# State-space products and modulation sums in output halves, kernels of four groups side by side, and a respread order of the state-space steps

## The chip, the cores and the metric

The kernel runs as one program on one core of a Trainium2 chip. The metric is the device time of one execution in microseconds. The kernel before took 1229.03 us (median of three executions, 1228.1 to 1229.23).

## What is computed

A trunk of two layers over 512 tokens of width 1024, batch 1, all in float32. Each layer is one gated mixer:

```python
mod = silu(c) @ ada_w + ada_b                 # shift, scale, gate
h = rms_norm(x, norm_g) * (1 + scale) + shift
proj = h @ w_in                               # 8008 columns, split among three branches
ya = hgrn2_mixer(...) * silu(hg_g)            # A: gated linear recurrence, 4 heads of 128
yb = dsa_mixer(...) * silu(at_g)              # B: indexer, top-128 keys a query, softmax attention
yc = s5_mixer(...) * silu(s5_g)               # C: complex diagonal state space, then a GLU
merged = sum over branches of sigmoid(merge_g) * (y_branch @ w_branch)
x = x + gate * (merged @ w_out)
```

The change is in branch C and in `mod`. Branch C splits its 512 channels into 32 groups of 16, each with a complex state of 64 (128 real numbers). Per group it drives the states from the inputs, `bu = bbar @ u`, runs `x_t = abar * x_(t-1) + bu_t` over the 512 tokens, and reads `y = c_re @ x_re - c_im @ x_im + d * u`, then a gelu and a gated linear unit (GLU).

## The kernel before, in words

**Dense work.** Each weight matrix is read in chunks of 128 rows x 4 x 256 columns (0.5 MB). A chunk passes through four slots `raw` (SyncE's DMA, line 639), is rounded into a high part by ScalarE (line 762) and left with a low part by GpSimd (lines 728 and 729), and TensorE makes of each product three: high x high, high x low and low x high (`three`, lines 1695 to 1697). Most chunks (`cm` steps) are 8 weight tiles by 512 tokens, so 24 matmuls of 128x512.

**Order.** The list that `schedule()` returns is the order of everything. Every engine walks the same list and does its own share of each step, in that order and no other. SyncE does so too, with all weight DMAs up to three chunks ahead sent before a step's own DMAs. A step of the list that makes an engine wait holds all of that engine's later steps. Helpers name the steps: `cm(name, j, half)` is one chunk of a dense product (`ag`, `sg`: the gate paths; `mg`: the merge gates; `wb`: the branch products), `s5(j, part)` a part of state-space quarter j, `tab(j, part)` its tables on VectorE, `gelu(k, part)` the gelu of quarter k, `fetch` / `more` / `rows` the modulation work, `load(kind, j)` one DMA on SyncE's queue.

**A state-space quarter** is eight groups, its tokens as 64 chunks of 8. All its products are plain float32 and each such matmul shows in the trace as two instructions.
- Tables: `tab(j, 0)` makes `wmat` (lines 1165 to 1167), `tab(j, 1)` makes `ca` (the same lines), `tab(j, 2)` the angles (lines 1194 to 1198), and ScalarE their sine and cosine at `tab(j, 3)`.
- `s5(j, 1)`: eight kernel products, 128x16 weights by 128 columns (line 1943), each to its own 128 columns of rows 0 to 15 in two banks; ScalarE copies them to `kt` (line 974). Then eight transposes of `wmat` to `wt` (line 1950). Of `kt`, eight small DMAs (`mtin`, line 683) build the block matrix `mt`.
- `s5(j, 2)`: eight products of 128x128 weights `wt` by 64 columns of inputs `u` (line 1958). VectorE turns them (lines 1210 and 1211).
- `s5(j, 5)`: one swap product of 128x128 by 512 (line 1963); VectorE subtracts, scans (line 1225) and turns (lines 1219 to 1227). `s5(j, 3)`: a second swap (line 1968), and VectorE adds it (line 1232).
- `s5(j, 4)`: for each group `mt` by `u` (line 1976) and, added to it, `ca` by the earlier states (line 1977), 128x128 weights by 64 and 63 columns. ScalarE copies the result (line 984), `ysave` writes it to memory (line 687), `yback` reads it back by channels (line 691).

**Modulation.** `fetch` asks for one chunk of `ada_w` (line 662) into one of three slots. The slots share memory with `mt` and `u`, so that the first fetch of a layer stands behind `ysave` of quarter 3. `more` sums its four row blocks on VectorE (lines 1298, 1304 and, for every second chunk, 1311). `rows` (step `adm`) is TensorE's share: after every second `more` it sums 128 partitions by two matmuls of 128x128 weights by one column (line 1758), and waits for the counter `ada_used` of the `more` steps:

```python
pe.wait_ge(ada_used, i + 1)
```

with `i + 1` equal to 2 for the first `rows` of a layer: its first two `more` must be done. There are 16 such steps in all. At the start of the program four steps `ad1` (line 1746) do the same for the first columns, with eight instructions each.

In the order before, the state-space steps of quarters 0 to 3 stand among 12 dense chunks (from `s5(0, 1)` to `s5(3, 4)`), and the first `rows` of a layer comes five dense chunks behind `s5(3, 4)`.

**Blocks of 64 and 32 columns** exist already in branch A: line 1878 writes 64x64 blocks to rows 0 to 63 and 64 to 127 of a bank in turn, line 1889 blocks of 32x32 to four row positions in turn, and line 1883 blocks of 32x32 to rows at 0 and 64 in turn.

## Time and profile before

| | |
|---|---|
| median of the executions | 1229.03 us |
| profiled execution | 1228.53 us, span 1226.6 us |
| TensorE busy | 1198.1 us of the span |
| VectorE busy | 885.9 us |
| ScalarE busy | 507.7 us |
| GpSimd busy | 478.7 us |
| granted TensorE clock | 0.998 |

The span runs from the first instruction to the last. An engine counts as busy while an instruction of it runs; matmuls overlap, each record lasting longer than the distance to the next, so what a row of matmuls costs is read from the starts of its neighbours. Idle time in front of an instruction is put down to what released it.

### The profile page before, as it was taken

Reading aid. Unit: us, or ns where it says so; the run is one execution under the profiler, and the core shown is the slowest. Engines: PE = TensorE matmul, PEld = TensorE weight load, DVE = VectorE, ACT = ScalarE, POOL = GpSimd, SP = SyncE. Lnnn points to the kernel's source line nnn. Section 1 sums busy time; section 2 is a strip of 40 time slices with the busy share of each in tenths; the row PEclk is TensorE's granted clock in tenths of the full one; section 3 lists DMA queues with packets and bytes.
Section 4 is the critical chain, followed back from the end, with each engine's and each line's share of the span. In section 5 each row is a group of like instructions: output and inputs, shape, how many; then the busy total and the mean of one; then the engine's idle time right before and its main releaser. Section 6 shows DMA issues by size and latency. Waiting matters only on the chain.

```text
span 1226.6 us, 18651 instructions
## 1 busy us (share of the span) xinstructions
PE 1198.1 (98%) x7300; PEld 955.2 (78%) x7300; DVE 885.9 (72%) x1467; ACT 507.7 (41%) x840; POOL 478.7 (39%) x336
## 2 busy tenths in 40 slices
PE   7999999999999999999999999999999999999998
PEld 4787777887788788888868777778777788888887
DVE  5796789857488776977947588887746777687252
ACT  5355324754443343342343632366453444234331
POOL 0143332253363234545415333323435352255551
PEclk9999999999999999999999999999999999999999
DMA  9442221132322435464615212212313322465322
GB/s 353 163 171 76 63 83 53 52 124 66 103 71 77 130 88 180 169 252 150 229 51 172 87 55 68 87 52 69 120 52 112 88 68 87 132 225 207 92 80 69
DMA packets 63447, 141.81 MB, mean 116 GB/s; under 512 B 29440, under 2 KB 31744, under 8 KB 62592
## 3 DMA queue, kind: packets, MB, share of 16 engines
q1 hardware_dynamic: 54016, 137.48, 34.4%
q10 hardware_dynamic: 9344, 3.15, 1.0%
q8 instruction: 58, 0.95, 0.3%
q14 instruction: 29, 0.24, 0.1%
HBM read 127.76 MB, written 10.49 MB: 113 GB/s over the span
## 4 chain that ended last, share of the span: by engine, by line
PE 90%; DVE 5%; ACT 1%; DMA 1%; SPq 1%; issue 1%; POOL 0%; ACTq 0%; DVEq 0%
PE bank L1695 24%; PE bank L1697 24%; PE bank L1696 24%; PE bank L1837 2%; PE bank L1847 1%; PE bank L1861 1%; PE bank L1943 1%; PE bank L1958 1%; PE bank L1889 1%; PE bank L1976 1%; PE bank L1977 1%; PE bank L1706 1%; DVE arena L1484 1%; DMA arena<-in_wada 1%; PE bank L1854 1%
## 5 line engine op out<-in xcount | busy, mean ns | idle before, releaser
L728 POOL TENSOR_TENSOR w_lo<-raw,w_hi 128x512 fp32r<-128x512 f32 (+1 forms) x166 | 237.5, 1431 | 727.2 <-ACT w_hi L762 727.0
L1695 PE MATMUL bank<-h_hi,w_hi 128*128 128x512 f32 x896 | 361.8, 404 | 4.7 <-ACT arena L839 2.6
L1697 PE MATMUL bank<-h_hi,w_lo 128*128 128x512 f32 x896 | 349.3, 390 | 0.0
L1696 PE MATMUL bank<-h_lo,w_hi 128*128 128x512 f32 x896 | 349.0, 389 | 0.0
L762 ACT ACTIVATE w_hi<-raw 128x1024 fp32r<-128x1024 f32 (+2 forms) x170 | 178.7, 1054 | 222.0 <-PE bank L1697 180.6
L729 POOL TENSOR_TENSOR w_lo<-raw,w_hi 128x512 fp32r<-128x512 f32 (+2 forms) x166 | 248.8, 1499 | 0.0
L1695 PEld LDWEIGHTS bank<-h_hi,w_hi 128*128 128x128 f32 x896 | 168.3, 188 | 48.8 <-issue 13.0
L1696 PEld LDWEIGHTS bank<-h_lo,w_hi 128*128 128x128 f32 x896 | 168.3, 188 | 38.2 <-issue 4.8
L1697 PEld LDWEIGHTS bank<-h_hi,w_lo 128*128 128x128 f32 x896 | 168.2, 188 | 35.8
L1695 PE MATMUL bank<-w_hi,h_hi 128*128 128x512 f32 (+1 forms) x256 | 97.2, 380 | 3.4 <-issue 1.5
L1696 PE MATMUL bank<-w_lo,h_hi 128*128 128x512 f32 (+1 forms) x256 | 94.9, 371 | 0.0
L1697 PE MATMUL bank<-w_hi,h_lo 128*128 128x512 f32 (+1 forms) x256 | 94.8, 370 | 0.0
L1695 PE MATMUL bank<-y_hi,w_hi 128*128 128x512 f32 x224 | 91.3, 408 | 0.0
L1697 PE MATMUL bank<-y_hi,w_lo 128*128 128x512 f32 x224 | 87.3, 390 | 0.0
L1696 PE MATMUL bank<-y_lo,w_hi 128*128 128x512 f32 x224 | 87.2, 389 | 0.0
L1695 PEld LDWEIGHTS bank<-w_hi,h_hi 128*128 128x128 f32 x256 | 48.0, 188 | 15.4 <-issue 6.4
L1697 PEld LDWEIGHTS bank<-w_hi,h_lo 128*128 128x128 f32 x256 | 48.1, 188 | 7.8
L1696 PEld LDWEIGHTS bank<-w_lo,h_hi 128*128 128x128 f32 x256 | 48.1, 188 | 6.9
L1429 DVE MATCH_REPLACE8 arena<-stat,arena 128x384 f32<-128x384 f32 (+2 forms) x96 | 51.6, 543 | 0.0
L1406 DVE SCALAR_TENSOR_TENSOR arena<-arena 128x256 f32<-128x256 f32 (+2 forms) x42 | 33.3, 792 | 24.2 <-ACT arena L861 21.6
L1426 DVE MAX8 stat<-arena 128x8 f32<-128x384 f32 (+2 forms) x96 | 50.1, 550 | 0.5
L1696 PEld LDWEIGHTS bank<-y_lo,w_hi 128*128 128x128 f32 x224 | 42.1, 188 | 10.2 <-issue 1.9
(291 smaller groups left out, 1774.6 us busy)
## 6 DMA issues: line engine op xcount, KB each, us to landing
raw<-in_wfull SPq DMA_DIRECT2D x170, 512.0 KB, 3.7
arena<-in_wada SPq DMA_DIRECT2D x48, 512.0 KB, 4.2
x_scratch<-xm SPq DMA_DIRECT2D x2, 2048.0 KB, 8.8
arena<-x_scratch SPq DMA_DIRECT2D x2, 2048.0 KB, 9.1
arena<-in_x SPq DMA_DIRECT2D x4, 512.0 KB, 7.0
arena<-in_s5m SPq DMA_DIRECT2D x2, 1024.0 KB, 6.3
u_scratch<-arena ACTq DMA_DIRECT2D x4, 512.0 KB, 4.3
arena<-u_scratch SPq DMA_DIRECT2D x8, 256.0 KB, 3.9
```

Source lines behind the costliest of these rows:

```text
L728: nc.gpsimd.tensor_tensor(lo[:, :half], raw_chunk(n)[:, :half], hi[:, :half].bitcast(F32), ALU.subtract)
L729: nc.gpsimd.tensor_tensor(lo[:, half:], raw_chunk(n)[:, half:], hi[:, half:].bitcast(F32), ALU.subtract).then_inc(lo_done, 1)
L762: nc.scalar.activation(chunk_view(n, w_hi[:, m % SPLIT_SLOTS]), raw_chunk(n), ACT.Copy).then_inc(hi_done, 1)
L1406: v.scalar_tensor_tensor(acc, rl[:, n % 2, 0:keys], w_h, acc, ALU.mult, ALU.add).then_inc(rl_used, 1)
L1426: found.append(mark(v.max(top, wk if r else acc)))
L1429: replaced[b] = mark(v.match_replace(wk, top, wk if r else acc, TAKEN))
L1484: return v.tensor_tensor(qk, qk, ends.broadcast_to([P, 2, S // m, m]), ALU.mult)
L1695: mm(out_, a_hi, b_hi, start=first, stop=False)
L1696: mm(out_, a_hi, b_lo, start=False, stop=False)
L1697: return mm(out_, a_lo, b_hi, start=False, stop=last)
L1706: ins = mm(dst[0:1, at:at + NCOL], cs[:, 2, k:k + 1], tiles[k // KC][:, k % KC], start=k == 0, stop=k == ND - 1)
L1837: mm(dst[:, 0:(b + 1) * P], iq_t[ps, h // 2, b * P:(b + 1) * P], ik_t[ps, 0:(b + 1) * P], start=True, stop=True).then_inc(full((step, 0)), 1)
```

## The change

Five edits:
1. The kernel products of a quarter take 32 weight columns instead of 16 (the 16 behind are the next group's and are not read) and go to rows 0, 32, 64 and 96 of one bank in turn; ScalarE copies them in four copies of 16 x 256 instead of two of 16 x 512. A quarter uses one bank fewer, and `mtin` waits for that one.
2. Each product of `s5(j, 2)` and `s5(j, 4)` is made twice, with 64 weight columns, to rows 0 to 63 and 64 to 127.
3. The same for the modulation sums `ad1` and `adm`.
4. The order: the state-space steps from `s5(0, 1)` to `s5(3, 4)` now stand among 16 dense chunks, four a quarter, with a chunk between part 2 and part 5 of every quarter; `uin` of quarters 2 and 3 is asked for earlier.
5. With that, the fetches of a layer all stand behind `s5(3, 4)`, and the first `rows` one dense chunk behind it.

```diff
@@ -162,17 +162,18 @@
         steps += cm("ag", 0) + load("uin", 0) + [("s5u", l, 1)] + gate("ag", 0, 0) + s5(0, 1) + tab(0, 3) + tab(1, 0)
-        steps += cm("ag", 1, 0) + s5(0, 2, 5) + load("mtin", 0, 0) + tab(1, 1, 2, 3) + gate("ag", 0, 1) + cm("ag", 1, 1)
-        steps += cm("mg1", 0, 0) + gate("ag", 1, 0, 1) + s5(0, 3) + cm("mg1", 0, 1) + load("mtin", 0, 1) + load("uin", 1) + load("mtin", 1, 0)
-        steps += s5(1, 1) + load("mtin", 1, 1) + load("ysave", 0) + tab(2, 0) + s5(0, 4) + load("yback", 0) + s5(1, 2) + tab(2, 1)
-        steps += cm("wb1", 0) + s5(1, 5) + cm("mg1", 1, 0) + s5(2, 1) + s5(1, 3) + tab(2, 2) + load("mtin", 2, 0) + tab(2, 3)
-        steps += load("mtin", 2, 1) + tab(3, 0) + cm("mg1", 1, 1) + s5(1, 4) + load("uin", 2) + load("uin", 3) + s5(2, 2, 5) + tab(3, 1)
-        steps += load("ysave", 1) + cm("wb1", 1) + gelu(0, 0) + cm("mg1", 2, 0) + s5(2, 3) + s5(3, 1) + load("ysave", 2) + tab(3, 2, 3)
-        steps += load("yback", 1) + s5(2, 4) + s5(3, 2) + load("mtin", 3, 0) + gelu(0, 1) + cm("mg1", 2, 1) + s5(3, 5) + load("mtin", 3, 1)
-        steps += gelu(1, 0) + gelu(2, 0) + cm("wb1", 2) + s5(3, 3) + cm("mg1", 3, 0) + load("yback", 2) + gelu(1, 1) + load("ysave", 3)
-        steps += fetch(2) + gelu(2, 1) + fetch(1) + s5(3, 4) + more(1) + cm("mg1", 3, 1) + cm("wb1", 3) + load("yback", 3) + more(1)
-        steps += cm("sg", 0) + gelu(0, 2) + gelu(1, 2) + cm("sg", 1, 0) + fetch(2) + gelu(3, 0) + more(1) + rows(1) + gelu(0, 3) + gelu(1, 3)
-        steps += more(1) + gelu(2, 2, 3) + cm("sg", 1, 1) + gelu(3, 1, 2) + more(1) + cm("mg2", 0, 0) + gelu(3, 3) + more(1) + fetch(1)
+        steps += cm("ag", 1, 0) + s5(0, 2) + load("mtin", 0, 0) + tab(1, 1) + gate("ag", 0, 1) + cm("ag", 1, 1) + s5(0, 5)
+        steps += load("mtin", 0, 1) + load("uin", 1) + cm("mg1", 0, 0) + gate("ag", 1, 0, 1) + s5(0, 3) + s5(1, 1) + tab(1, 2, 3)
+        steps += cm("mg1", 0, 1) + s5(0, 4) + load("uin", 2) + load("mtin", 1, 0) + s5(1, 2) + load("ysave", 0) + tab(2, 0)
+        steps += cm("wb1", 0) + s5(1, 5) + load("mtin", 1, 1) + load("yback", 0) + tab(2, 1) + cm("mg1", 1, 0) + cm("mg1", 1, 1)
+        steps += s5(1, 3) + s5(2, 1) + tab(2, 2, 3) + load("mtin", 2, 0) + cm("wb1", 1) + s5(1, 4) + load("uin", 3) + load("ysave", 1)
+        steps += s5(2, 2) + load("mtin", 2, 1) + cm("mg1", 2, 0) + s5(2, 5) + tab(3, 0) + load("yback", 1) + cm("mg1", 2, 1) + s5(2, 3)
+        steps += gelu(0, 0) + tab(3, 1) + cm("wb1", 2) + s5(2, 4) + load("ysave", 2) + tab(3, 2, 3) + gelu(0, 1) + cm("mg1", 3, 0)
+        steps += s5(3, 1) + load("yback", 2) + load("mtin", 3, 0) + gelu(1, 0) + cm("mg1", 3, 1) + s5(3, 2) + load("mtin", 3, 1)
+        steps += gelu(1, 1) + cm("wb1", 3) + s5(3, 5) + gelu(2, 0) + cm("sg", 0, 0) + s5(3, 3) + gelu(0, 2) + gelu(2, 1) + cm("sg", 0, 1)
+        steps += s5(3, 4) + load("ysave", 3) + gelu(0, 3) + gelu(1, 2) + fetch(3) + load("yback", 3) + more(1) + fetch(1) + cm("sg", 1, 0) + more(1)
+        steps += gelu(1, 3) + fetch(1) + more(1) + rows(1) + fetch(1) + gelu(3, 0) + gelu(2, 2) + more(1) + cm("sg", 1, 1) + gelu(2, 3) + gelu(3, 1, 2)
+        steps += more(1) + cm("mg2", 0, 0) + gelu(3, 3) + more(1)
         steps += cm("mg2", 0, 1) + fetch(1) + more(2) + fetch(1) + cm("mg2", 1, 0) + rows(1) + cm("mg2", 1, 1) + fetch(1) + first_gates()
@@ -334,7 +335,7 @@
-    "s5": lambda s: ((), (0, 1, 2, 3), (4,), (6,), (7,), (5,))[s[3]],
+    "s5": lambda s: ((), (0, 2, 3), (4,), (6,), (7,), (5,))[s[3]],
 }
@@ -346,6 +347,9 @@
 NPOW = CH + 1
+COL_HALF = P // 2
+HALVES = (slice(0, 64), slice(64, 128))
+KT_ROWS = 32
 HB = P // 2
@@ -463,6 +467,7 @@
         par = region(S5_0 + 2048, 4, G, GC)
+        par_flat = region(S5_0 + 2048, 4 * G * GC)
         y_cm = region(S5_0 + 4096, NW, S)
@@ -675,7 +680,6 @@
                         wait_read(sp, (key, 0))
-                        wait_read(sp, (key, 1))
                         sp.wait_ge(mt_clear, l + 1)
@@ -966,14 +970,15 @@
                     if part == 1:
-                        for q in range(2):
-                            src = wait_full(act, (key, q))
-                            if q == 0 and (l or j):
-                                act.wait_ge(mt_in, 16 * CH * (NW * l + j))
-                            nc.scalar.activation(kt[0:GC, 4 * q:4 * q + 4],
-                                                 src[0:GC].rearrange("p (a b) -> p a b", a=4),
-                                                 ACT.Copy).then_inc(read((key, q)), 1)
+                        src = wait_full(act, (key, 0))
+                        if l or j:
+                            act.wait_ge(mt_in, 16 * CH * (NW * l + j))
+                        for at in range(4):
+                            ins = nc.scalar.activation(
+                                kt[0:GC, at:QG:4],
+                                src[KT_ROWS * at:KT_ROWS * at + GC, 0:2 * P].rearrange("p (q b) -> p q b", q=2), ACT.Copy)
+                        ins.then_inc(read((key, 0)), 1)
                         for q in range(2):
@@ -1743,8 +1748,10 @@
                         for kh in range(2):
-                            last = mm(dst[:, ct:ct + 1], ad_in[4 * b + 2 + kh][:, 0, ct * P:(ct + 1) * P], ones[:, 0:1],
-                                      start=kh == 0, stop=kh == 1)
+                            for low in (0, COL_HALF):
+                                at = ct * P + low
+                                last = mm(dst[low:low + COL_HALF, ct:ct + 1], ad_in[4 * b + 2 + kh][:, 0, at:at + COL_HALF],
+                                          ones[:, 0:1], start=kh == 0, stop=kh == 1)
                     last.then_inc(full((step, 0)), 1)
@@ -1755,8 +1762,10 @@
                     for ct in range(2):
-                        last = mm(bank[BANKS.uses[key][0]][:, c - 1 + ct:c + ct], ada[:, i // 2 % 2, ct * P:(ct + 1) * P],
-                                  ones[:, 0:1], start=True, stop=True)
+                        for low in (0, COL_HALF):
+                            at = ct * P + low
+                            last = mm(bank[BANKS.uses[key][0]][low:low + COL_HALF, c - 1 + ct:c + ct],
+                                      ada[:, i // 2 % 2, at:at + COL_HALF], ones[:, 0:1], start=True, stop=True)
                     last.then_inc(ada_mm, 1)
@@ -1937,12 +1946,13 @@
                         pe.wait_ge(s5_w, q_no + 1)
-                        for q in range(2):
-                            dst = wait_free(pe, (key, q))
-                            for g in range(4):
-                                last = mm(dst[0:GC, g * P:(g + 1) * P], par[:, 0, QG * j + 4 * q + g],
-                                          ca[:, 4 * q + g, 0:CH].rearrange("p m c -> p (m c)"), start=True, stop=True)
-                            last.then_inc(full((key, q)), 1)
+                        dst = wait_free(pe, (key, 0))
+                        for g in range(QG):
+                            at, q = KT_ROWS * (g % 4), g // 4
+                            first = GC * (QG * j + g)
+                            last = mm(dst[at:at + KT_ROWS, q * P:(q + 1) * P], par_flat[:, first:first + KT_ROWS],
+                                      ca[:, g, 0:CH].rearrange("p m c -> p (m c)"), start=True, stop=True)
+                        last.then_inc(full((key, 0)), 1)
                         pe.wait_ge(wm_ready, q_no + 1)
@@ -1955,7 +1965,8 @@
                         for g in range(QG):
-                            last = mm(dst[:, g * NCH:(g + 1) * NCH], wt[:, g], u_j[:, g], start=True, stop=True)
+                            for ps in HALVES:
+                                last = mm(dst[ps, g * NCH:(g + 1) * NCH], wt[:, g, ps], u_j[:, g], start=True, stop=True)
                         last.then_inc(full((key, 4)), 1)
@@ -1973,9 +1984,12 @@
                             a_ = g * NCH
-                            mm(dst[:, a_:a_ + NCH], mt[:, g], u_j[:, g], start=True, stop=False)
-                            last = mm(dst[:, a_ + 1:a_ + NCH], ca[:, g, 1:NPOW].rearrange("p m c -> p (m c)"),
-                                      zz[:, g, 0:NCH - 1], start=False, stop=True)
+                            by_out = ca[:, g, 1:NPOW].rearrange("p m c -> p (m c)")
+                            for ps in HALVES:
+                                mm(dst[ps, a_:a_ + NCH], mt[:, g, ps], u_j[:, g], start=True, stop=False)
+                            for ps in HALVES:
+                                last = mm(dst[ps, a_ + 1:a_ + NCH], by_out[:, ps],
+                                          zz[:, g, 0:NCH - 1], start=False, stop=True)
                         last.then_inc(full((key, 7)), 1)
...
                     j, h = step[1], step[2]

```

## Rows read from the trace of the kernel before

**Rows 1.** The page, part 1: busy time, share of span, instructions.

```profile
PE 1198.1 (98%) x7300; PEld 955.2 (78%) x7300; DVE 885.9 (72%) x1467; ACT 507.7 (41%) x840; POOL 478.7 (39%) x336
```

**Rows 2.** The page, part 4: the chain that ended last, by engine.

```profile
PE 90%; DVE 5%; ACT 1%; DMA 1%; SPq 1%; issue 1%; POOL 0%; ACTq 0%; DVEq 0%
```

**Rows 3.** Waits of TensorE's own: total us, times, longest us.

```profile
PE bank L1963 <- DVE arena L1210: 3.4, 4, 0.9
...
PE bank L1958 <- DMA arena<-u_scratch: 0.5, 1, 0.5
```

**Rows 4.** Timeline, TensorE, kernel products: start, us, line, count [idle before].

```profile
358.29 0.39 PE L1697 MATMUL bank<-h_hi,w_lo 128*128 128x512 f32 x1
358.60 1.92 PE L1943 MATMUL bank<-arena 128*16 128x128 f32 x16
360.45 1.09 PE L1950 MATMUL bank<-cst,arena 128*128 128x128 f32 x8
...
361.62 0.40 PE L1696 MATMUL bank<-h_lo,w_hi 128*128 128x512 f32 x1
```

**Rows 5.** Timeline, TensorE, branch A: 32 columns to two row positions.

```profile
176.02 0.39 PE L1696 MATMUL bank<-w_lo,h_hi 128*128 128x512 f32 x1
176.25 0.39 PE L1697 MATMUL bank<-w_hi,h_lo 128*128 128x512 f32 x1
176.56 0.70 PE L1883 MATMUL bank<-arena 128*32 128x32 f32 x32
...
177.53 0.39 PE L1696 MATMUL bank<-w_lo,h_hi 128*128 128x512 f32 x1
```

**Rows 6.** Timeline and groups by form, TensorE, branch A: 64 columns; 32 columns.

```profile
182.86 0.69 PE L1878 MATMUL bank<-arena 128*64 128x64 f32 x16
...
L1889 PE MATMUL bank<-arena 128*32 128x32 f32 x1536 | 18.6, 199 | 1.9 <-ACT arena L861 1.7
```

**Rows 7.** Timeline, TensorE, parts 2 and 5 of quarter 0.

```profile
366.88 1.89 PE L1958 MATMUL bank<-arena 128*128 128x64 f32 x16
369.63 1.12 PE L1963 MATMUL bank<-arena,cst 128*128 128x512 f32 x2 [0.85 <-DVE arena L1210]
...
370.83 0.40 PE L1696 MATMUL bank<-h_lo,w_hi 128*128 128x512 f32 x1
```

**Rows 8.** Timeline, TensorE, part 4 of quarter 3, first and last.

```profile
463.45 0.41 PE L1976 MATMUL bank<-arena 128*128 128x64 f32 x2
...
467.33 0.39 PE L1696 MATMUL bank<-h_lo,w_hi 128*128 128x512 f32 x1
```

**Rows 9.** Timeline, TensorE, first modulation sum of layer 0.

```profile
494.11 0.39 PE L1697 MATMUL bank<-h_hi,w_lo 128*128 128x512 f32 x1
494.33 0.50 PE L1758 MATMUL bank<-cst,ada 128*128 128x1 f32 x4
...
495.01 0.39 PE L1696 MATMUL bank<-h_lo,w_hi 128*128 128x512 f32 x1
```

**Rows 10.** Timeline, SyncE, behind part 4 of quarter 3; ScalarE's copy, by form.

```profile
469.16 0.33 SPq L687 DMA_DIRECT2D y_scratch<-arena  x1
469.53 1.39 SPq L662 DMA_DIRECT2D arena<-in_wada  x3
...
L984 ACT ACTIVATE arena<-bank 128x512 f32<-128x512 f32 x4 | 2.3, 585 | 2.5 <-PE bank L1977 2.5
```

**Rows 11.** Timeline, VectorE, first two modulation steps of layer 0.

```profile
473.66 0.35 DVE L1298 TENSOR_SCALAR ada<-arena,cs 128x256 f32<-128x256 f32 x1 [5.68 <-DMA arena<-in_wada]
...
474.20 0.48 DVE L1304 SCALAR_TENSOR_TENSOR ada<-arena,cs,ada 128x256 f32<-128x256 f32 x1
...
482.13 1.51 DVE L1304 SCALAR_TENSOR_TENSOR ada<-arena,cs,ada 128x256 f32<-128x256 f32 x1
...
487.98 0.42 DVE L1311 TENSOR_TENSOR ada<-ada,arena 128x256 f32<-128x256 f32 x1
```

**Rows 12.** Busy time by windows: length, then PE, PEld, DVE, ACT, POOL.

```profile
358.60:467.20 108.60, 106.38 (x594) 87.86 (x594) 85.39 (x91) 44.44 (x64) 39.69 (x26) 1.00 0.35 91
```

## The prediction

> **What bounds the kernel now.** I read the page's busy times first: TensorE works 1198.1 us of a span of 1226.6 us, and no other engine passes 72% [rows 1]. The chain that ended last lies 90% on TensorE [rows 2]. So a microsecond less on TensorE is a microsecond less of the whole, as long as nothing else arrives later than it does now. Its own waits came next: in the part that the change touches there are five, four of them before the swap product (3.4 us together) and one before the first product of quarter 2 in layer 0 (0.5 us) [rows 3]. Then I took the timeline around each product that is changed, since busy times of short matmuls overlap and say little. As price of a stretch I take the distance between the starts of chunk matmuls on both sides of it, less 0.23 us for each chunk matmul in between, which is their usual distance (176.02 to 176.25) [rows 5].
>
> **Kernel products.** The stretch of kernel products and transposes costs 361.62 - 358.29 - 2 x 0.23 = 2.87 us. The eight transposes run (1.09 - 0.27) / 7 = 0.117 us apart, where 0.27 us is the length of one record: about 0.87 us. That leaves 2.00 us for 16 kernel instructions, which are (1.92 - 0.27) / 15 = 0.11 us apart [rows 4]. What do they cost in four row positions? Branch A shows it: 1536 instructions of 32 columns to four positions keep TensorE busy for 18.6 us, 12 ns each, though one lasts 199 ns [rows 6]; 32 instructions to two positions cost 177.53 - 176.25 - 2 x 0.23 = 0.82 us, of which the matmuls (spread over 0.70 - 0.20 = 0.50 us) leave 0.31 us for going into blocks and back out [rows 5]. The moving side here is 128 columns, 0.11 us an instruction, so four side by side take 0.11 us: 16 instructions are 4 x 0.112 = 0.45, plus 0.31, 0.76 us. **Saved: 2.00 - 0.76 = 1.24 us**, eight times. If only two went side by side it would be 0.79; if none, 0.
>
> **Products in halves.** 16 instructions of 64 columns in two positions take 0.69 us from the first start to the last end, (0.69 - 0.22) / 15 = 0.031 us apart, or in pairs 0.058 [rows 6]. That is the very shape of the new part 2: 128 rows, 64 weight columns, 64 moving columns. Part 2 before: 16 instructions (1.89 - 0.27) / 15 = 0.108 to 0.112 us apart, 1.79 us [rows 7]. After: 32 instructions, 16 x 0.058 + 0.31 = 1.24 us. **Saved 0.55 us**, eight times. Part 4 before: 467.33 - 463.45 - 0.23 = 3.65 us for 32 instructions [rows 8]. After: 64, 32 x 0.058 + 0.31 = 2.17 us. **Saved 1.48 us**, eight times. The low end of both is no gain: if a half's weight load waited for the other's, two halves would cost what one whole does now. The row of branch A speaks against that end, so I take its price.
>
> Together 8 x (1.24 + 0.55 + 1.48) = 26.2 us. Twice in each layer part 4 and the next quarter's part 2 now stand back to back and go into halves once: 4 x 0.31 = 1.2 us more.
>
> **The way into blocks.** A chunk matmul is followed after 0.31 us by the first block matmul (176.25 to 176.56) [rows 5], against 0.22 us before a product of full width (494.11 to 494.33) [rows 9]. The Trainium skill (TensorEngine Tiling (Array Packing), Tiling Modes, Key Properties) says that "Changing tiling mode (not just tile) drains the TensorE"; the trace agrees, with 0.09 us at the way in and some 0.3 us in all. Without that rule the three saved terms would each be 0.31 us larger, 7.4 us together.
>
> **Modulation sums.** The first sum costs 495.01 - 494.11 - 2 x 0.23 = 0.44 us for four instructions [rows 9]. After: eight, in four pairs, 4 x 0.058 + 0.31 = 0.54 us. That is **a loss** of 0.1 us, 16 times: 1.6 us. In `ad1` the same arithmetic gives 8 x 0.112 = 0.90 against 8 x 0.058 + 0.31 = 0.77 us, four times, 0.5 us gained, and none if the transfers of the start set the pace there; I take 0.5.
>
> **Waits removed.** Parts 2 and 5 of quarter 0 cost together 370.83 - 366.88 - 0.23 = 3.72 us [rows 7], of which the products are 1.79 and two swaps of 0.43 us each, 0.88: 1.05 us is waiting for VectorE. A chunk now stands between them everywhere, and 5.5 us of other work (24 x 0.23) cover VectorE's 1.5 us. There are four such places [rows 3]: 4.2 us. The earlier `uin` gives back 0.5 us in layer 0. The ScalarE copies of the kernel products go from two to four, half as long each; ScalarE is busy 41% [rows 1] and the DMAs behind them have over 25 us until part 4: nothing.
>
> The gain so far: 26.2 + 1.2 - 1.6 + 0.5 + 4.2 + 0.5 = **31.0 us**.
>
> **A wait added: the first modulation sum.** The first `rows` of a layer needs two `more`, these need two fetched blocks, and the fetches need `ysave` of quarter 3, as their slots lie on memory that part 4 reads. Before, five dense chunks (27 us) stand between `s5(3, 4)` and `rows`; after, one. Take T as the last start of part 4. ScalarE sees it at T + 0.3 and copies 0.59 us; it may first have a weight chunk to round, so the copy ends between T + 0.9 and T + 1.3. SyncE then issues `ysave` (0.33 us with the gap 0.37), and the fetches behind it: the first starts at about T + 1.6 [rows 10]. Its data were used 473.66 - 469.53 = 4.1 us after its issue began [rows 10, 11], so the first `more` begins at T + 5.7. It takes 2 x 0.35 and two sums of 0.48, with starts a little apart 1.4 us, up to 7.2. The second is four sums and one add: 4 x 0.48 + 0.42 = 2.3 us when GpSimd rests and 487.98 + 0.42 - 482.13 = 6.3 us when it doesn't [rows 11]. GpSimd splits the next chunk just then, for some 3 of those microseconds, so I take 4.5: done at T + 11.7. TensorE is through with its one chunk at T + 5.5. It waits **6.2 us**, once a layer: 12.4 us. Both ends: 3.5 us (all fast) and 11 us (both `more` slow, ScalarE late). TensorE's whole queue stands behind that wait, and the rounding of further chunks with it, as their slots come free with TensorE.
>
> The Trainium skill (SBUF — State Buffer, SBUF: two separate sides) calls the port pair of VectorE and GpSimd an exclusive lock held for a whole instruction; the trace agrees, with the same sum at 0.48 and 1.51 us. By that rule alone, GpSimd idle during TensorE's stall, the second `more` would come nearer to its fast end.
>
> **VectorE's queue.** Between `s5(0, 1)` and `s5(3, 4)` VectorE works 85.4 of 108.6 us now [rows 12]. After, the stretch holds 16 chunks instead of 12, four more of 5.5 us, less 4 x 3.3 us of products and 3 us of waits: some 114 us, and VectorE has one `wb` chunk, the gate product of `sg` and two gelu parts more, some 10 us. 95 of 114 us is as dense as before (83% against 79%), but its tables stand now right before a part 1: `s5(2, 1)` follows `s5(1, 3)` at once and needs `tab(2, 1)`, which is behind a `wb` chunk and the scan of quarter 1. Likewise `s5(3, 3)` is one chunk behind `s5(3, 5)` with a `wb` chunk before the scan. A wait on VectorE cost TensorE 0.85 us where it was [rows 7]; I take one of each kind, 2 us a layer, **4 us**; between 0 and 10 in all.
>
> **Sum.** 1228.5 (the profiled execution: span 1226.6 and 1.9 around it) - 31.0 + 12.4 + 4 = 1213.9. The median shown is 0.5 above the profiled execution: 1214.4. I forecast **1214 us**, 15 below the median before.
>
> **Rivals.**
> 1. *The added waits don't bite.* Fast `more`, blocks that land early, no lag of VectorE: 1229 - 31 + 0 to 7 = 1198 to 1205. For it: both are priced from averages of a VectorE whose instructions take threefold times by chance of GpSimd. Against: the chain copy, issue, landing, two `more` has a floor of 9.2 us against 5.5 us of cover. 0.17.
> 2. *The added waits bite hard.* 11 us at each first sum and 8 us or more of lag: 1229 - 31 + 22 + 5 = 1225, or the drains are longer where the blocks are wider (0.27 us each way instead of 0.31 in all, over 40 ways in and out: 9 us): 1222 to 1228. 0.20.
> 3. *VectorE's queue becomes the bound: slower.* If VectorE falls a table behind in each quarter, part 1 waits in all eight quarters. It decides from 31 - 12.4 = 18.6 us of lag, 2.3 us a quarter, and one table of 1.5 us an instruction and three instructions behind would be 4.5: 1229 - 31 + 12.4 + 36 = 1246. Against it: it has 19 us of idle time in the stretch. 0.07.
> 4. *Halves don't run side by side here*, as they accumulate, or read one moving row at once: parts 2 and 4 gain nothing and pay the way in and out, 8 x 2 x 0.31 = 5 us lost, where I have 16.2 gained: 1214 + 21 = 1235, slower. Against it is rows 6, the same shape in the same kernel. 0.05.
>
> **Chances.** My forecast, 1205 to 1222, has 0.51. Faster by over 0.2% (what a measurement of this kernel can tell from no change, 2.5 us): the forecast, rival 1 and most of rival 2, 0.86. Within 0.2%: 0.04, the far end of rival 2. Slower: 0.10, of it 0.07 by rival 3 and the rest by rival 4, part of which would come out even. The range that holds 8 in 10 leaves out the lowest twentieth and the slower cases: 1201 to 1225.
>
> **What would show each step.** The kernel products: 16 records within some 0.7 us where 1.92 are now, and the first 0.31 us behind a chunk matmul. Part 2: 32 records in 1.2 us; part 4: 64 in 2.1 us. The modulation sum: 0.54 us for eight. The waits of line 1963 gone from TensorE's list, and a new one of 4 to 11 us twice, before the first modulation sum, released by VectorE's add (line 1311), with VectorE idle before it until an `ada_w` block lands. Small waits before the kernel products of quarter 2 and the second swap of quarter 3. The forecast is wrong if that large wait is missing, if part 4 stays near 3.6 us, or if waits on VectorE in the state-space stretch exceed 10 us together.

## The result and the profile after

The changed kernel takes 1222.82 us (median of 16 executions, 1219.42 to 1227.73), the kernel before 1228.03 us (16 executions, 1225.49 to 1234.27). The ratio is 0.9963 (95% interval 0.9952 to 0.9974): 5 us faster where 15 were forecast. 1222.8 lies inside the wide range of 1201 to 1225, but near its end and outside the 1205 to 1222 of the forecast itself, and two thirds of the gain are missing. The profiled execution of after took 1222.6 us (span 1220.4), 5.9 us less than that of before.

The page of after, busy times and then the chain by engine, answers to [rows 1] and [rows 2]:

```profile
PE 1179.1 (97%) x7780; PEld 926.8 (76%) x7780; DVE 875.9 (72%) x1467; ACT 511.3 (42%) x856; POOL 491.6 (40%) x336
...
PE 80%; DVE 12%; issue 3%; ACT 3%; DMA 1%; SPq 0%; POOL 0%; DVEq 0%; ACTq 0%
```

TensorE is busy 19.0 us less, but the span has shrunk by 6.2 us only. VectorE has gone from 5% to 12% of the chain: TensorE now waits. Its own waits (line, releaser: total us, times, longest) answer to [rows 3]:

```profile
PE bank L1767 <- DVE ada L1316: 6.0, 2, 3.2
PE bank L1969 <- ACT arena L986: 5.9, 2, 3.0
...
PE bank L1953 <- DVE arena L1172: 4.6, 2, 2.8
```

The five waits of before are gone, 3.9 us. In their place stand six, once in each layer: before the first modulation sum (L1767), before part 2 of quarter 3 (L1969) and before the kernel products of quarter 2 (L1953), 16.5 us together. TensorE's other waits sum up to the same within 0.3 us in both.

**The products** came out close to their prices. TensorE's timeline in after (start, us, line, form, count); first the kernel products, against [rows 4]:

```profile
355.92 0.39 PE L1702 MATMUL bank<-h_hi,w_lo 128*128 128x512 f32 x1
356.24 0.64 PE L1953 MATMUL bank<-arena 128*32 128x128 f32 x16
356.81 1.09 PE L1960 MATMUL bank<-cst,arena 128*128 128x128 f32 x8
...
357.98 0.39 PE L1701 MATMUL bank<-h_lo,w_hi 128*128 128x512 f32 x1
```

With 0.23 us taken off for each of two chunk matmuls the stretch is 357.98 - 355.92 - 0.46 = 1.60 us, where it was 2.87. The transposes are the same, so the kernel products went from 2.00 to 0.73. Next, part 2 by itself, part 4 by itself, and the two back to back, against [rows 7] and [rows 8]:

```profile
362.99 0.39 PE L1702 MATMUL bank<-h_hi,w_lo 128*128 128x512 f32 x1
363.31 1.15 PE L1969 MATMUL bank<-arena 128*64 128x64 f32 x32
...
364.72 0.39 PE L1701 MATMUL bank<-h_lo,w_hi 128*128 128x512 f32 x1
...
384.13 0.39 PE L1702 MATMUL bank<-h_hi,w_lo 128*128 128x512 f32 x1
...
386.37 1.10 PE L1969 MATMUL bank<-arena 128*64 128x64 f32 x32
...
387.74 0.39 PE L1701 MATMUL bank<-y_lo,w_hi 128*128 128x512 f32 x1
...
474.53 0.39 PE L1702 MATMUL bank<-h_hi,w_lo 128*128 128x512 f32 x1
474.85 0.34 PE L1989 MATMUL bank<-arena 128*64 128x64 f32 x4
...
476.64 0.29 PE L1991 MATMUL bank<-arena 128*64 128x63 f32 x4
...
477.20 0.40 PE L1701 MATMUL bank<-h_lo,w_hi 128*128 128x512 f32 x1
```

Part 2 alone: 364.72 - 362.99 - 0.46 = 1.27 us (1.79 before). Part 4 alone: 477.20 - 474.53 - 0.46 = 2.21 us (3.65 before). Both together, four times: 387.74 - 384.13 - 0.46 = 3.15 us (5.44 before).

**The clock** is the line that I had no term for. Busy time by windows in after (window; length; busy us of PE, PEld, DVE, ACT and POOL, each with its instructions; granted clock; DMA share; GB/s):

```profile
453.87:457.28 3.41, 3.41 (x36) 3.00 (x35) 1.56 (x3) 1.09 (x3) 0.00 (x0) 0.50 0.68 131
484.59:491.41 6.82, 6.03 (x21) 4.88 (x22) 6.05 (x14) 0.72 (x1) 0.00 (x0) 0.50 1.00 296
...
1085.33:1088.75 3.42, 3.42 (x9) 2.68 (x9) 3.38 (x7) 2.10 (x3) 1.06 (x1) 0.50 0.94 301
sum 20.48, PE 19.38 PEld 16.25 DVE 15.54 ACT 7.25 POOL 4.02; mean PE 3.88 PEld 3.25 DVE 3.11 ACT 1.45 POOL 0.80
```

Five stretches, one at each of five of the six waits, 20.48 us in all, stand at a granted clock of 0.50, that is 1.2 instead of 2.4 GHz (the two not shown begin at 1003.41 and 1051.20). They don't begin at the end of the wait exactly: the earliest 0.79 us before it (484.59, the wait ends at 485.38), the latest 1.78 us behind it (1085.33, the wait ends at 1083.55). In the kernel before there was one of 3.41 us in the first 30 us of the program, and in both kernels the last few microseconds. That early stretch stands in nine of the fourteen profiles of this case, before's among them, and not in after's. Chunk matmuls in such a stretch start 0.43 us apart instead of 0.23:

```profile
485.38 0.59 PE L1767 MATMUL bank<-cst,ada 128*64 128x1 f32 x8 [2.75 <-DVE ada L1316]
...
487.35 0.63 PE L1700 MATMUL bank<-h_hi,w_hi 128*128 128x512 f32 x1
487.78 0.63 PE L1701 MATMUL bank<-h_lo,w_hi 128*128 128x512 f32 x1
```

The Trainium skill (TensorE: Matmul & The Clock Gate, What's actually happening) says "the default state is throttled, and activity releases the throttle"; this trace agrees, 0.50 from within 1.8 us of the end of each of those five waits, and 1.00 again after 3.4 or 6.8 us.

### The profile page after: what moved, and what is told of

Its sections match the earlier page's. It is cut to its first block, busy times and chain, and to the rows that moved or that the text cites. A ratio compares the mean times of both kernels' runs of the same rounds, so it can differ in the third digit from the quotient of the medians.

```text
span 1220.4 us, 19621 instructions
## 1 busy us (share of the span) xinstructions
PE 1179.1 (97%) x7780; PEld 926.8 (76%) x7780; DVE 875.9 (72%) x1467; ACT 511.3 (42%) x856; POOL 491.6 (40%) x336
## 3 DMA queue, kind: packets, MB, share of 16 engines
q10 hardware_dynamic: 9344, 3.15, 1.1%
## 4 chain that ended last, share of the span: by engine, by line
PE 80%; DVE 12%; issue 3%; ACT 3%; DMA 1%; SPq 0%; POOL 0%; DVEq 0%; ACTq 0%
PE bank L1700 22%; PE bank L1702 22%; PE bank L1701 21%; PE bank L1846 2%; PE bank L1856 1%; PE bank L1870 1%; DMA arena<-in_wada 1%; DVE arena L1171 1%; DVE arena L1170 1%; PE bank L1898 1%; PE bank L1969 1%; DVE arena L1489 1%; PE bank L1863 1%; DVE stat L1431 1%; PE bank L1942 1%
## 5 line engine op out<-in xcount | busy, mean ns | idle before, releaser
L732 POOL TENSOR_TENSOR w_lo<-raw,w_hi 128x512 fp32r<-128x512 f32 (+1 forms) x166 | 242.6, 1461 | 708.2 <-ACT w_hi L766 708.2
L733 POOL TENSOR_TENSOR w_lo<-raw,w_hi 128x512 fp32r<-128x512 f32 (+2 forms) x166 | 256.3, 1544 | 0.0
L1700 PEld LDWEIGHTS bank<-y_hi,w_hi 128*128 128x128 f32 x224 | 42.7, 191 | 10.1 <-issue 1.4
```

What stands on the lines that cost most here:

```text
L732: nc.gpsimd.tensor_tensor(lo[:, :half], raw_chunk(n)[:, :half], hi[:, :half].bitcast(F32), ALU.subtract)
L733: nc.gpsimd.tensor_tensor(lo[:, half:], raw_chunk(n)[:, half:], hi[:, half:].bitcast(F32), ALU.subtract).then_inc(lo_done, 1)
L1700: mm(out_, a_hi, b_hi, start=first, stop=False)
```

## Experiments

Ratios are against the kernel before, measured on the same chip beside each run.

### The new order taken back: e1

All edits of products stay, and the list of steps is that of before.

```diff
-        steps += cm("ag", 1, 0) + s5(0, 2) + load("mtin", 0, 0) + tab(1, 1) + gate("ag", 0, 1) + cm("ag", 1, 1) + s5(0, 5)
+        steps += cm("ag", 1, 0) + s5(0, 2, 5) + load("mtin", 0, 0) + tab(1, 1, 2, 3) + gate("ag", 0, 1) + cm("ag", 1, 1)
...
```

> All the edits of products (kernel products four side by side, halves in parts 2 and 4, halves in the modulation sums) in the order of before. Theory 'the order pays it back': the products alone give about 30 us on TensorE, and the long new waits and the clock drops behind them belong to the new order, so this comes near 1228 - 30 + 1.4 + (0 to 5 for VectorE's lag) = 1198 to 1205 us, with the four waits of the swap product kept and no stretch of half clock but that of the start. Rival 'VectorE's queue pays it back': with TensorE faster, the old order, denser by four chunks, makes VectorE late at many steps; then it is no faster than the changed kernel, 1218 us or more, with waits on VectorE of over 15 us in the state-space stretch.

Measured: 1219.96 us, ratio 0.9942 (0.9924 to 0.9959). TensorE's waits in it:

```profile
PE bank L1968 <- DMA arena<-u_scratch: 5.9, 2, 3.5
PE bank L1988 <- issue: 4.7, 2, 2.6
...
PE bank L1973 <- DVE arena L1214: 3.4, 4, 0.9
```

My theory that the order alone pays the gain back fell: the faster products don't bring it in the old order either, and have waits of 14.0 us there in the three rows shown, only 3.9 of which before had, and 2.8 more for ScalarE, with 13.6 us of half clock at the two waits for the load. With some 3.4 us less of TensorE work in a quarter (27.2 by eight), the input load of quarter 2 (`uin`, asked for behind `s5(1, 4)`) comes late, and part 4 waits too (the profile shows no releaser). The rival, VectorE's queue alone, has the time right (1218 us or more) but not the reason: the largest wait is for a load.

### The new order alone: e2

The list of after, with the products of before.

```diff
-        steps += cm("ag", 1, 0) + s5(0, 2, 5) + load("mtin", 0, 0) + tab(1, 1, 2, 3) + gate("ag", 0, 1) + cm("ag", 1, 1)
+        steps += cm("ag", 1, 0) + s5(0, 2) + load("mtin", 0, 0) + tab(1, 1) + gate("ag", 0, 1) + cm("ag", 1, 1) + s5(0, 5)
...
```

> The new order with the products of before. Theory: the wait before the first modulation sum comes from the order alone, so it stands here at about 3 us twice with half clock behind it, while the waits on VectorE and ScalarE at part 1 and part 2 shrink as TensorE is 3.7 us a quarter slower; 4.7 us of old waits go. 1228 - 4.7 + 6 + 3 to 10 = 1232 to 1239 us, slower than before. Rival (the order is good by itself, its waits come only with the faster products): 1224 us or less.

Measured: 1237.93 us, ratio 1.0094 (1.0072 to 1.0117), as the theory has it. Two of its waits:

```profile
PE bank L1759 <- DVE ada L1312: 5.8, 2, 2.9
...
PE bank L1944 <- DVE arena L1168: 2.2, 2, 1.2
```

The order costs 0.9% with the old products, and the wait for the modulation sum is as long as in after. It is the order's own, not the faster products'. Half clock stands at only one of its two waits for that sum.

Taken with e1, the faster products are worth 0.6% in the old order (ratio 0.9942) and 1.3% in the new one (1.0094 to 0.9963). The new order costs 0.9% with the old products, and with the faster ones the intervals of after and e1 overlap: as it stood, it was not shown to gain anything.

### The first modulation sum a chunk later: e3

```diff
-        steps += gelu(1, 3) + fetch(1) + more(1) + rows(1) + fetch(1) + gelu(3, 0) + gelu(2, 2) + more(1) + cm("sg", 1, 1) + gelu(2, 3) + gelu(3, 1, 2)
+        steps += gelu(1, 3) + fetch(1) + more(1) + fetch(1) + gelu(3, 0) + gelu(2, 2) + more(1) + cm("sg", 1, 1) + rows(1) + gelu(2, 3) + gelu(3, 1, 2)
```

> The changed kernel with the first modulation sum of each layer one dense chunk later. Theory: the two waits (2.7 and 3.2 us idle, 3.65 and 3.3 us in all) go entirely, as a chunk is 5.5 us of cover, and with them the half clock behind them, which lasted 6.8 and 3.4 us, 5.1 us of lost work: 1222.8 - 7 - 5 = 1211 us (1209 to 1214). Rival (the clock falls for another reason, such as blocks of few columns, not for the idle time): 1216 us, with the half clock still behind these sums.

Measured: 1214.63 us (1210.39 to 1219.04), ratio 0.9899 (0.9867 to 0.9931), 0.6 us above what the theory has (1209 to 1214) and below the rival's 1216, though single executions pass that. The wait of L1767 is gone from the list and so is the half clock behind it, as only the theory has it. The step, whose waits take 6.0 us, was worth some 8 (0.9963 - 0.9899, of 1228), although the wait of L1953 grew by 1.1, now with half clock at both of its places:

```profile
PE bank L1953 <- DVE arena L1172: 5.7, 2, 2.8
```

### The same wait filled with products: e4

Five more products ahead of that wait, of 128x128 by 384 columns into a part of the bank that nothing reads; nothing else changes.

```diff
+                    if c == 17:
+                        for _ in range(5):
+                            mm(bank[BANKS.uses[key][0]][:, P:S], ident, cst[:, 0:S - P], start=True, stop=True)
                     pe.wait_ge(ada_used, i + 1)
```

> The changed kernel with five extra products of 128x384 (results unused, 3.2 us) between the chunk and the first modulation sum of each layer, so that TensorE works while it waits for VectorE. Theory (the half clock follows TensorE's idle time): the sum begins no earlier, but the clock stays whole behind it: 1222.8 - 5 = 1217.5 us (1216 to 1220). Rival (the half clock doesn't come from the idle time): 1223 us, with half clock at these two places as now.

Measured: 1220.4 us (1217.61 to 1225.06), ratio 0.9955 (0.9938 to 0.9972). The half clock behind the sums is gone from the trace (10.2 us of it are left at other waits, of 20.5 in after), so it does follow the idle time. But the time, 1217.5 by the theory, is not told apart from that of after. By itself e4 shows no price of the half clock; e10 does the same more cleanly.

Another reason for the fall of the clock, the blocks of few columns, doesn't fit: e4 keeps all the blocks and has no half clock behind these sums, and e2, with products of full width, has it at one of them.

### Copies ahead of the sine: e5

On top of e3, ScalarE does the sine and the sigmoid of the gelu behind its copies for quarter 3, not ahead of them.

```diff
-        steps += gelu(0, 0) + tab(3, 1) + cm("wb1", 2) + s5(2, 4) + load("ysave", 2) + tab(3, 2, 3) + gelu(0, 1) + cm("mg1", 3, 0)
-        steps += s5(3, 1) + load("yback", 2) + load("mtin", 3, 0) + gelu(1, 0) + cm("mg1", 3, 1) + s5(3, 2) + load("mtin", 3, 1)
+        steps += gelu(0, 0) + tab(3, 1) + cm("wb1", 2) + s5(2, 4) + load("ysave", 2) + tab(3, 2) + cm("mg1", 3, 0)
+        steps += s5(3, 1) + tab(3, 3) + gelu(0, 1) + load("yback", 2) + load("mtin", 3, 0) + gelu(1, 0) + cm("mg1", 3, 1) + s5(3, 2) + load("mtin", 3, 1)
```

> The kernel with the later modulation sum (1214.6 us), and besides ScalarE's sine of quarter 3 and the sigmoid of the first gelu behind its copies of quarter 3's kernels and transposes. Theory: the 2.95 us that TensorE idles before part 2 of quarter 3 is those two functions, each behind VectorE, with a table load of 1.28 us each; with them behind the copies the wait goes in both layers, and with it a stretch of 3.4 us half clock each: 1214.6 - 2 x 3.2 - 2 x 1.6 = 1205 us (1203 to 1208). Rival (ScalarE's copies are late because the transposes themselves are): 1213 to 1216 us, the wait unchanged.

Measured: 1205.31 us (1205.0 to 1207.76), ratio 0.9823 (0.981 to 0.9837), as expected. Why those copies came late shows in ScalarE's timeline of after:

```profile
446.79 0.64 ACT L968 ACTIVATE arena<-arena 128x512 f32<-128x512 f32 x1 [6.84 <-DVE arena L1203]
...
448.05 1.28 ACT L999 ACT_TABLE_LOAD   x1
...
450.84 1.52 ACT L978 ACTIVATE arena<-bank 16x256 f32<-16x256 f32 x4
452.38 1.09 ACT L986 ACTIVATE arena<-bank 128x512 f32<-128x512 f32 x2
```

ScalarE stands idle 6.84 us at the sine, as VectorE's angles aren't ready. Then come a table load, a sigmoid and the rounding of a chunk (1.04 us). So the copies end only at 453.47. TensorE ran out of work at 450.76 and took part 2 up at 453.72:

```profile
453.72 1.89 PE L1969 MATMUL bank<-arena 128*64 128x64 f32 x32 [2.96 <-ACT arena L986]
```

With the two steps behind the copies only one new wait is left in e5, L1953. By its traces, after loses 6.0 + 5.9 - 1.1 = 10.8 us of waits against e5, and 20.5 - 6.8 = 13.7 us more at half clock, half of which is lost, 6.9 us: 17.7. The spans differ by 17.6.

### Quarter 2 a chunk later as well: e6

```diff
-        steps += s5(1, 3) + s5(2, 1) + tab(2, 2, 3) + load("mtin", 2, 0) + cm("wb1", 1) + s5(1, 4) + load("uin", 3) + load("ysave", 1)
+        steps += s5(1, 3) + tab(2, 2, 3) + cm("wb1", 1) + s5(2, 1) + load("mtin", 2, 0) + s5(1, 4) + load("uin", 3) + load("ysave", 1)
...
```

> Both edits before, and part 1 of quarter 2 one dense chunk later, with quarter 2's parts 2, 5, 3 and 4 a chunk later each. Theory: the wait of 2.8 us for the table of quarter 2 is VectorE's queue and goes with a chunk of cover, with its half clock: another 2 x 2.8 + 2 x 1.6 = 9 us, 1196 to 1200 us, if nothing of the shifted quarter is late. Rival (VectorE is full, and a wait taken away comes back at a later step): 1205 us or more, with a new wait on VectorE of 2 us or more in the same stretch.

Measured: 1215.83 us, ratio 0.9904 (0.9891 to 0.9918), 10.5 us above e5. The rival won:

```profile
PE bank L1953 <- DVE arena L1172: 7.2, 2, 4.3
PE bank L1989 <- issue: 4.9, 2, 2.5
```

The wait of quarter 2 is gone, but these rows stand later, at 450.6 and 1042.2 us: now the kernel products of quarter 3 wait for their table, and part 4 of quarter 2 waits ahead of them (444.2 and 1035.9 us). The chunk that quarter 2 got is one that quarter 3 no longer has. That VectorE's line is too full for both is my reading of these rows; for the wait of part 4 the profile shows no releaser.

### The modulation sums whole: e7

e5, with the sums as in the kernel before, except `ad1` at the start.

```diff
-                        for low in (0, COL_HALF):
-                            at = ct * P + low
-                            last = mm(bank[BANKS.uses[key][0]][low:low + COL_HALF, c - 1 + ct:c + ct],
-                                      ada[:, i // 2 % 2, at:at + COL_HALF], ones[:, 0:1], start=True, stop=True)
+                        last = mm(bank[BANKS.uses[key][0]][:, c - 1 + ct:c + ct], ada[:, i // 2 % 2, ct * P:(ct + 1) * P],
+                                  ones[:, 0:1], start=True, stop=True)
```

> The kernel with the copies first, but with the modulation sums (not those at the start) of full width again. Theory: 16 sums at 0.54 us against 0.45: 1.4 us faster than that kernel. Rival (halves cost nothing, as the loads are side by side): the same time.

Measured: 1208.04 us (1205.92 to 1209.44), ratio 0.9839 (0.9825 to 0.9852), against 0.9823 of e5: the intervals overlap. It is 2.7 us above e5 where 1.4 below was expected. The 1.3 us that the stretches give (below) didn't show in the time: this profile has two stretches of 3.41 us at half clock that e5's hasn't (at 22.82 and 729.38), 3.4 us lost, and the mean clock is 0.994 against 0.997. Whether the edit brought them is open.

### The input load earlier in the old order: e8

e1, with `uin` of quarter 2 right behind `s5(0, 4)`.

```diff
-        steps += s5(1, 1) + load("mtin", 1, 1) + load("ysave", 0) + tab(2, 0) + s5(0, 4) + load("yback", 0) + s5(1, 2) + tab(2, 1)
+        steps += s5(1, 1) + load("mtin", 1, 1) + load("ysave", 0) + tab(2, 0) + s5(0, 4) + load("uin", 2) + load("yback", 0) + s5(1, 2) + tab(2, 1)
...
```

> All edits of products in the order of before, and only the load of quarter 2's inputs asked for earlier, right behind part 4 of quarter 0. Theory: the wait on that load (3.5 and 2.4 us) goes, and the half clock behind it (6.8 us each): 1220 - 6 - 6 = 1208 us (1206 to 1212). Rival (another step is late right behind it): 1215 us or more.

Measured: 1216.91 us, ratio 0.9919 (0.9904 to 0.9935). The theory (1208) missed and the rival came true. The 5.9 us wait for `u_scratch` is gone, but the median is only 3 us below e1's, and their intervals overlap. The rest was there to be waited for by the next in line:

```profile
PE bank L1988 <- DVE arena L1236: 5.0, 2, 3.0
...
PE bank L1968 <- ACT arena L985: 4.5, 4, 1.7
```

So in the old order the faster products meet several producers that are late by nearly the same amount. Still, with this one load moved the old order is faster than the changed kernel (0.9919 against 0.9963, the intervals apart). The new order comes out ahead with e5's moves (0.9823).

### The transposes ahead of the kernel products: e9

e5, with the eight transposes, whose inputs are ready, done first. The body of their loop is unchanged.

```diff
                     if part == 1:
+                        pe.wait_ge(wm_ready, q_no + 1)
+                        for q in range(2):
+                            dst = wait_free(pe, (key, 2 + q))
...
                         pe.wait_ge(s5_w, q_no + 1)
```

> The kernel with the copies first (1205.3 us), and in part 1 of every quarter the transposes ahead of the kernel products, which alone wait for the second table. Theory: 0.9 us of transposes move into the wait of 2.8 us in each layer, 1.8 us in all, and with an idle stretch of 1.9 us the half clock behind it may stay away, up to 1.6 us each: 1200 to 1203.5 us. Rival (the order of products in part 1 makes no difference, as ScalarE's copies of them come in their old order and delay part 2): 1205 us or more.

Measured: 1204.97 us (1203.71 to 1206.51), ratio 0.9815 (0.9797 to 0.9833), e5's 0.9823. The wait is shorter by the 0.85 us of the transposes, and the clock falls behind it all the same:

```profile
409.91 0.77 PE L1959 MATMUL bank<-arena 128*32 128x128 f32 x16 [1.98 <-DVE arena L1172]
```

Its profile has another stretch of 3.41 us at half clock in the first 30 us of the program, which e5's hasn't, 1.7 us, as much as both shorter waits give. The gain was not shown.

### The wait filled: e10

e5, with six products of 128x128 by 256 columns ahead of the wait of the kernel products of quarter 2, into the half bank that they leave unused.

```diff
...
+                        if j == 2:
+                            for _ in range(6):
+                                mm(dst[:, 2 * P:S], ident, cst[:, 0:2 * P], start=True, stop=True)
+                            pe.wait_ge(s5_w, q_no + 1)
```

> The kernel with the copies first, and six extra products of 128x256 (results unused, some 2.6 us) on TensorE ahead of the wait for quarter 2's second table. Theory: the wait costs its 2.8 us as before, but the clock stays whole behind it: 1205.3 - 2 x 1.6 = 1202 us (1201 to 1204), and no stretch of half clock at these two places. Rival (the drops don't follow from this idle time): 1205 to 1206 us with the half clock as before.

Measured: 1203.49 us (1202.19 to 1204.91), ratio 0.9803 (0.9785 to 0.9821), as expected; the intervals of the ratios of e5 and e10 overlap, while none of their single executions do. TensorE's timeline, e5 and then e10:

```profile
408.26 1.08 PE L1953 MATMUL bank<-arena 128*32 128x128 f32 x16 [2.83 <-DVE arena L1172]
409.27 1.97 PE L1960 MATMUL bank<-cst,arena 128*128 128x128 f32 x8
```

```profile
405.40 2.75 PE L1953 MATMUL bank<-cst 128*128 128x256 f32 x12
408.42 0.65 PE L1958 MATMUL bank<-arena 128*32 128x128 f32 x16 [0.26 <-DVE arena L1172]
408.99 1.09 PE L1965 MATMUL bank<-cst,arena 128*128 128x128 f32 x8
```

The table is ready at the same time in both (the kernel products start at 408.26 and 408.42), so the filling removes no wait. It removes what comes behind: the kernel products take 0.65 instead of 1.08 us and the transposes 1.09 instead of 1.97. The mean clock is 1.000, and only the end of the program stands at half. The gain is smaller than the 3.4 us that two stretches of half clock cost by the trace: 1.8 us by the medians, 1.4 us by the spans. By its median this is the fastest of all versions: 2.0% less than before, 1.6% less than after.

### Two terms taken out of e5: e11 and e12

e11 has parts 2 and 4 whole, e12 the kernel products of before.

```diff
-                            for ps in HALVES:
-                                last = mm(dst[ps, g * NCH:(g + 1) * NCH], wt[:, g, ps], u_j[:, g], start=True, stop=True)
+                            last = mm(dst[:, g * NCH:(g + 1) * NCH], wt[:, g], u_j[:, g], start=True, stop=True)
...
```

> The kernel with the copies first, but parts 2 and 4 of full width as before. By the records of the two traces the halves take 20 us less on TensorE (part 4 alone 1.81 against 3.65 us, part 2 alone 1.29 against 1.79, both together 2.73 against 5.4). The waits for the table (5.7 us and their half clock, 3 us) shrink by what VectorE gains in time, some 3.5 us a layer. Theory: 1205.3 + 20 - 8 = 1217 us (1214 to 1221). Rival (VectorE paces the stretch, so that the halves give nothing that lasts): under 1210 us.

```diff
-                        dst = wait_free(pe, (key, 0))
-                        for g in range(QG):
-                            at, q = KT_ROWS * (g % 4), g // 4
...
+                        for q in range(2):
+                            dst = wait_free(pe, (key, q))
+                            for g in range(4):
+                                last = mm(dst[0:GC, g * P:(g + 1) * P], par[:, 0, QG * j + 4 * q + g],
+                                          ca[:, 4 * q + g, 0:CH].rearrange("p m c -> p (m c)"), start=True, stop=True)
```

> The kernel with the copies first, but the kernel products as before, 16 columns one after the other in two banks. By the records these take 2.02 against 0.74 us, 1.28 us eight times, 10.2 us. Theory: the waits for the table shrink by two to three quarters' share, 2 x 2.6 us, with some of the half clock: 1205.3 + 10.2 - 6 = 1209.5 us (1207 to 1213). Rival (nothing lasts): 1205 to 1206 us.

Measured: e11 1218.17 us, ratio 0.9924 (0.9907 to 0.994), 12.9 us above e5 (12.4 by the ratios); e12 1212.75 us, ratio 0.9877 (0.986 to 0.9895), 7.4 above (6.6 by the ratios). Both within what was expected. The 20 us in the expectation of e11 was too much, as it left the first matmul of a stretch out of the reading; by the rows above the halves save 4 x 2.29 + 4 x 1.44 + 4 x 0.52 = 17.0 us. Of the 17.0 and the 10.2 us (eight times 1.27) that the edits take off TensorE, the time shows less, because slower products give VectorE's table more time. The wait before the kernel products in e11, then e12 (5.7 in e5):

```profile
PE bank L1953 <- DVE arena L1172: 3.2, 2, 1.7
```

```profile
PE bank L1952 <- DVE arena L1172: 3.3, 2, 1.7
```

Neither has a half clock behind it; both have 3.41 us of it near the program's start, where e5 has 6.83 behind its two waits, so 1.7 us in the difference. 17.0 - 2.5 - 1.7 = 12.8 for e11 (12.9 measured), 10.2 - 2.4 - 1.7 = 6.1 for e12 (7.4).

## Why the prediction was wrong

**Right.** The terms of the products: kernel products 0.73 us (0.76 forecast), part 2 1.27 (1.24), part 4 2.21 (2.17), the saving of parts 4 and 2 back to back. (Part 2 and part 4 were priced at 0.058 us a pair; by the spacing of 0.031 us that the prediction gives beside it a pair is 0.062, which makes 1.30 and 2.29. The measured values lie between the two.) Together 10.2 + 17.0 = 27.2 us, where 26.2 + 1.2 = 27.4 was forecast. The modulation sum took longer, as said:

```profile
510.14 0.39 PE L1702 MATMUL bank<-h_hi,w_lo 128*128 128x512 f32 x1
510.46 0.40 PE L1767 MATMUL bank<-cst,ada 128*64 128x1 f32 x8
...
511.12 0.39 PE L1701 MATMUL bank<-h_lo,w_hi 128*128 128x512 f32 x1
```

511.12 - 510.14 - 0.46 = 0.52 us (0.54 forecast, 0.44 in [rows 9]), 16 times: 1.3 us lost. The waits of lines 1963 and 1958 [rows 3] are gone, for the 4.7 us that I took: 3.9 us idle, and 0.16 us beyond it for each of the five, as said below. The `ad1` term of 0.5 us was not measured by itself.

**Right in place, wrong in size: the first modulation sum.** Forecast 6.2 us, measured 2.75 and 3.22. SyncE's, then VectorE's rows of after, against [rows 10] and [rows 11]:

```profile
477.60 0.33 SPq L691 DMA_DIRECT2D y_scratch<-arena  x1
477.97 1.40 SPq L667 DMA_DIRECT2D arena<-in_wada  x3
```

```profile
481.79 0.35 DVE L1303 TENSOR_SCALAR ada<-arena,cs 128x256 f32<-128x256 f32 x1 [2.54 <-DMA arena<-in_wada]
...
484.81 0.42 DVE L1316 TENSOR_TENSOR ada<-ada,arena 128x256 f32<-128x256 f32 x1
```

The chain runs as described: copy, `ysave`, fetch, landing 3.8 us after the issue (4.1 forecast), then two `more`. With T = 476.64 the fetch starts at T + 1.3 (1.6 forecast). The two `more` take 485.23 - 481.79 = 3.4 us, where 1.4 + 4.5 were forecast: each sum took 0.48 us. GpSimd's last instruction ahead of them ended at 480.40, so it had nothing to do meanwhile. The prediction had considered just that and still added up with 4.5 us. TensorE was through with its chunk at T + 6.0, not T + 5.5. Both waits are even below my own bound (3.5 to 11 us) and below the 4 to 11 us that I named as the sign: the floor of 9.2 us for the chain was 8.7. The step that put the wait near the middle of that bound was the wrong one.

**Half right: VectorE's queue.** The wait before `s5(2, 1)` is there, 1.75 and 2.84 us. Its tables meet GpSimd, 2.44 us and not 1.36:

```profile
400.32 2.44 DVE L1170 TENSOR_TENSOR arena<-pw,arena 128x1152 f32<-128x1152 f32 x1
...
405.17 2.31 DVE L1172 TENSOR_TENSOR arena<-arena 128x1152 f32<-128x1152 f32 x1
```

The one before `s5(3, 3)` isn't in the list. 4.6 us in all for the 4 forecast, by luck: one of the two kinds is missing, and the other is larger than taken.

**Wrong: "nothing" for ScalarE's copies.** I priced their length and number against a ScalarE that is busy 41%, and not their place in its line. Part 2 of quarter 3 needs the `wt` copies of quarter 3, one chunk after `s5(3, 1)`, and the new order puts `tab(3, 3)` and a gelu ahead of them. That costs 2.96 us in each layer, 5.9 us; e5, which moves these two steps alone relative to e3, gave back 0.76% of the time.

**Wrong: a wait was priced by its length alone.** This is the term that decides. The waits sum up to 16.5 us, as forecast (12.4 + 4), by errors that cancel: the modulation wait 6.4 us too high, ScalarE's 5.9 us left out. But five of them have a stretch at half clock behind them. TensorE is busy 19.4 us in these and was 3.4 in such a stretch before: (19.4 - 3.4) / 2 = 8.0 us more. The waits account for 9.7 us of that; the 1.7 us against it are before's early stretch, which comes and goes from profile to profile (e1 lacks it, e2 has it). And a last record outlasts the distance to the next by 0.39 - 0.23 = 0.16 us, so that each wait costs that much beyond its idle time, 1 us for six.

**The sum put right**: 1228.5 - 27.2 + 1.3 - 0.5 - 4.7 + 16.5 + 1.0 + 8.0 = 1222.9, for a profiled execution of 1222.6. Of the 9 us between this and the forecast of 1214, 8.0 are the clock and 1.0 the record. That the half clock costs real time, too, shows in the spread: over the 16 executions of after the mean granted clock goes from 0.988 to 0.996, and the time follows it, 1227.0 to 1227.7 us at 0.988 and 0.989, 1219.4 to 1219.5 at 0.996.

No single rival describes the outcome: rival 1 had the size of the modulation wait, and rival 2 the time, but not its reason.

## What to carry to other kernels

When an edit or an order adds a wait on TensorE, add to its idle time what the granted clock shows behind waits of such a length: here 3.4 us or more at half clock (1.7 us lost) at 22 of the 27 waits of 2 us and more in all profiles, so that removing them gave more than their length, and filling one with products that nobody reads gave back some of what lay behind it. When products get faster, walk the in-order line of each producer (ScalarE too, however idle) up to the next use: what an instruction stands behind decides, not how busy its engine is. A small piece moved in such a list can be worth more than the edit that it accompanies: e5 differs from after by three steps and gains 17 us, where the halves of parts 2 and 4 are worth 12.9 us (e11).

## What the runs showed of the hardware

- The half clock did not follow the length of a wait strictly. It came behind idle times of 2.75, 2.84, 2.96 and 3.22 us in after and 1.98 us in e9; it did not come behind 1.75 us in after, 1.5 to 1.7 us in e11 and e12, nor behind longer ones: 2.84 us in e2, 2.12 and 2.60 us in e1, 2.48 us in e6 and 3.00 us in e8. In e7 a stretch began at 729.38 us behind three short idle times (0.53, 0.31 and 0.63 us) within 2.5 us. I don't know what sets these cases apart, and no experiment was made on it.
- Four blocks of 32 weight columns in four row positions take about the time of one: 16 instructions with 128 moving columns went from 2.00 us one after the other to 0.73 us, the way in and out included. Two halves of 64 weight columns, at 64 moving columns, took part 4 from 3.65 to 2.21 us. With one moving column the same edit is a loss (0.44 to 0.52 us); that the way in and out of blocks is the reason is my reading.
- ScalarE's table load takes 1.28 us. The Trainium skill (ScalarE: Activation LUTs, What ACT_TABLE_LOAD costs) gives about 1283 ns for it, as here, and adds a drain of 1380 ns. The timeline has no such gap: the sine before it ends at 447.33 + 0.71 = 448.04, the load starts at 448.05, and the sigmoid 0.02 us after its end.
